# Hybrid decoder step on eight cores: second logits and value products nearer to the first, sums of probabilities spread, first head's keys fetched early

## The chip, the cores and the metric

The kernel runs on the 8 cores of one Trainium2 chip. Each core computes its own 256 of the 2048 prompt positions and one of the 8 sampled sequences; the cores exchange nothing. The metric is the device time of the slowest core, in microseconds (us). Engines are named as in the profile: PE (matrix products), PEld (its weight loads), DVE (vector), ACT (scalar), POOL (GpSimd), SP (issues most of the DMAs).

## The reference

One layer of a hybrid decoder, in float32, cut to what matters here:

```python
p = x @ w_in                                  # q | k | v | forget-gate logits | pooling channels
logf = log_sigmoid(f_logit + b_f)             # per head
s = q . k * HEAD_DIM**-0.5 + qc[t] - kc[s]    # qc, kc: cumulative sums of logf
att = softmax(where(causal, s, -1e30)) . v    # 8 heads of 64
pool = windows of 2/4/8/16 positions, mean minus token, mapped and scaled
x1 = LayerNorm(ALPHA * x + concat(att, pool) @ w_out)
x2 = LayerNorm(ALPHA * x1 + ConvFFN(x1))      # gelu(gate) * val with a causal width-3 conv
```

The prompt has 2048 positions and no past; each sampled sequence has 8 new positions and a paged cache of 8192 keys and values, whose pages are gathered through a page table.

## The kernel before, in words

Every float32 operand of a product is split into a rounded part (`_hi`) and the rest (`_lo`), and three products (hi by hi, hi by lo, lo by hi) are added up. ACT rounds, DVE or POOL makes the rest. Every engine has its own program in a fixed order; a step waits on counters that other engines raise.

**Stage one** (`stage_project`, names that begin with `A_`) walks the list `ITEMS` of 60 slots k. In each slot PE projects one piece of prompt values (j below 4) or keys (j from 4), and beside it works on the sampled sequence: slots 0 to 24 turn the cached keys and make its logits, slots 31 to 57 (`PV_AT` to `NEW_PV_AT` - 1) multiply its probabilities by cached values (`times_v`, line 536), 64 pieces `tau` in all. The values come by gathers that POOL issues (line 1166) into a ring of four; ACT rounds each (`values_high`, line 721), DVE makes the rest (`values_rest`, line 968), in the slot before the one that uses it. DVE also takes the maximum off the logits (`less_top`), sums the exponentials (`partial_sum`, line 962, four sums at slots 30 to 33; `total`, line 1004, at slot 35) and makes the rest of the probabilities (`probs_rest`, line 973). The rows `aug`, which carry the gates' cumulative sums into the attention's products, are made at slots 53 to 58 (`GATES_AT` on) and stored to memory, as are the prompt's keys (`sc_k`) and values (`sc_v`).

**Stage two** (`stage_attention`, `B_`) is the prompt's attention. SP, PE, ACT, DVE and POOL each go on from stage one into it without a barrier. Ahead of the loop PE makes two of four value tiles that are left over (`tail_chunk`), 16 chunks; the other 16 chunks are spread over the first `TAIL_STEPS` = 14 steps. Then come steps t. A step holds up to three things on PE, in this order: first logits of pair t of key tiles (`logits(1, t)`: lines 1336 and 1337, four products), second logits of pair t - `LAG` (the same with the negated maximum added), and value products of pair t - `PV_LAG` (lines 1382 to 1384, six products). There are 8 pairs to a head and 8 heads, so 64 pairs, and 64 + 19 = 83 steps. DVE takes the maximum of each first logits; ACT takes the exponential of each second logits and rounds it; POOL makes the rest.

A head's maximum has a way of its own. First logits of head h are steps 8h to 8h + 7. At the end of step 8h + 8 PE turns the maximum (line 1355), DVE reduces it to a column, at the end of step 8h + 9 PE turns that into a row (line 1361), in step 8h + 10 ACT and DVE split it (`mrow`, lines 1452 and 1513), and SP sends its two parts into the queries' array by two small DMAs (line 1293). The first of the head's second logits, in step 8h + `LAG`, waits for both (`m_in`). None of these places depends on `LAG`.

SP's queue in stage two, per head: the `mrow` DMAs of head h, then keys of head h + 2 (each half waits until second logits have freed its buffer), values, and a block of `w_out`. Keys of a half come as a `ka` part, a `kb` part and the `aug` rows (line 1251). For heads 0 to 2 only the first 64 partitions of `ka` are filled from memory, and POOL copies them to the other 64 (`twin`, line 1612).

**Stage three** (`C_`) is output projection, norms and the feed-forward part, behind a barrier; the change does not touch it.

Of the kernel before, what the change touches and what calls it, by code (L numbers as in the profile page):

```python
# [150 lines left out]
def stage_project(nc, io, sc, keep, ctx):  # L151
# [9 lines left out]
    NEW_PV_AT = PV_AT + V_SLOTS  # L161
    CHUNK = 8
# [40 lines left out]
    with ExitStack() as banks:  # L203
# [5 lines left out]
        late_at = m.at  # L209
# [28 lines left out]
        cs, ch = m.alias("cs", [P, 2, P], F32, late_at), m.alias("ch", [P, 4, P], F32R, late_at + 8 * P)  # L238
# [95 lines left out]
        def sync(sp):  # L334
# [43 lines left out]
            sp.dma_start(io["pool_prompt"], ut[:, :, MAXW + QC - (MAXW - 1):]).then_inc(s["stored"], 16)  # L378
# [239 lines left out]
        def scalar(act):  # L618
# [173 lines left out]
        def vector(dve):  # L792
# [287 lines left out]
            for k, (gi, j) in enumerate(ITEMS):  # L1080
# [29 lines left out]
                if SPREAD_AT + 2 <= k < SPREAD_AT + 2 + CHUNKS // 2:  # L1110
                    partial_sum(k - SPREAD_AT - 2)
# [3 lines left out]
                if k == PV_AT + 4:  # L1115
                    total()
# [55 lines left out]
def stage_attention(nc, io, sc, keep, ctx):  # L1172
    PAIRS = TILES // 2
    STEPS = H * PAIRS
    LAG, PV_LAG = 15, 19
# [16 lines left out]
    TAILS, TAIL_STEPS = 4, 14  # L1192
# [10 lines left out]
    with ExitStack() as banks:  # L1203
        m = Mem(nc, ctx, "B", keep["at"], keep["mix_at"], banks)
        ident, identb, causal, hmask, q_hi, q_lo, e = (keep[n] for n in ("ident", "identb", "causal", "hmask", "q_hi", "q_lo", "e"))
        ka, kb = m.sb("ka", [P, KB, SEQ], F32R), m.sb("kb", [P, KB, SEQ], F32R)
# [27 lines left out]

        def sync(sp):
            def load_k(h, half):
# [41 lines left out]
            load_k(0, 1)  # L1278
# [34 lines left out]
        def tensor(pe):  # L1313
            def logits(kind, i):
                h, p, n = i // PAIRS, i % PAIRS, turn[kind, i]
                b = h % KB
                if kind == 1 and p % (PAIRS // 2) == 0:
                    half = p // (PAIRS // 2)
                    pe.wait_ge(k_in[b][half], 48 + 64 * (h // KB))
# [11 lines left out]
                for a in range(2):  # L1331
# [4 lines left out]
                    nc.tensor.matmul(out, ka[:, b, keys], qa[:, h, cols], start=True, stop=False, skip_group_check=True)  # L1336
                    last = nc.tensor.matmul(out, kb[rows, b, keys], qb[rows, h, cols], start=False, stop=not masked,  # L1337
# [65 lines left out]
            pe.wait_ge(s["q_aug"], 16)  # L1403
# [175 lines left out]
        def gpsimd(pool):  # L1579
# [18 lines left out]

            pool.wait_ge(keep["sampled_put"], 1)
# [5 lines left out]
            def twin(h, half):  # L1605
                keys = slice(half * HALF, (half + 1) * HALF)
                pool.wait_ge(k_in[h][half], 48)
                if h or half:
                    pool.wait_ge(s["twin_done"], 2 * h + half)
                else:  # L1610
                    pool.wait_ge(s["between_set"], 1)
                nc.gpsimd.tensor_copy(ka[HD:P, h, keys], ka[0:HD, h, keys]).then_inc(s["twin_done"], 1)  # L1612
# [538 lines left out]
def build(nc, io, sc):  # L2151
    with ExitStack() as outer:
# [17 lines left out]
                                  ("own_stored", 16 * 2), ("stored", 16 * 6), ("aug_stored", 16 * 10))  # L2170
# [117 lines left out]
```

## Time and profile before

| what | value |
|---|---|
| runs shown | 762.37, 764.0, 765.26 us; median 764.0 |
| profiled execution | 760.87 us, its slowest core's span 758.8 us (2.07 us lie around it) |
| spans of cores 0 to 7 | 758.6, 745.0, 752.9, 756.3, 758.8, 753.7, 754.1, 757.2 us |
| PE busy on core 4, the page's core | 689.9 us, 91% of the span |
| stage one on core 4 | to 343.7 us |
| attention's steps on core 4 | from 354.06 us to about 494.7 us |
| stage three on core 4 | from 500.9 us |

PE is busy for 91% of the span, so what is to be read is its idle time: where it waits, for whom, and what the granted clock is behind the wait. The page shows core 4; cores 0 and 4 are the slowest and differ in where they wait.

### The profile page before, as it was taken

The numbers are of one execution on the slowest core, as the hardware profiler recorded it, in microseconds if no ns is written. First come the engines' busy times: TensorE is split into PE (matmuls) and PEld (weight loads), VectorE is DVE, ScalarE is ACT, GpSimd is POOL, SyncE is SP. The second block draws the span as 40 slices with busy tenths as digits, with TensorE's granted clock in tenths as the row PEclk, the third lists the DMA queues.
The fourth block names the chain that finished last, engine by engine and source line by source line (L and its number), as shares of the span: only waits on it lengthen the run. The fifth ranks groups of instructions, "written<-read, shape, count | busy, mean of one in ns | idle before, by whom it ended". The sixth has DMA issues, their size and how long they took to land. (4 is left out here: it accounts for less than half of the span.)

```text
span 758.8 us, 14168 instructions; the slowest of 8 cores (745.0 to 758.8 us)
## 1 busy us (share of the span) xinstructions
PE 689.9 (91%) x5341; PEld 665.8 (88%) x5341; DVE 490.0 (65%) x864; ACT 378.2 (50%) x728; POOL 291.1 (38%) x408
## 2 busy tenths in 40 slices
PE   3999999999989896997989999969599999999992
PEld 3989999999979895987889999959499999999991
DVE  3656757677686463564736765668779999847515
ACT  4346545343435353322245556736388778745312
POOL 0126222221013232201256667605759676541033
PEclk9999999999999998898999999979899999999997
DMA  8979797876468978528887877041356555327401
GB/s 243 249 225 215 230 255 200 236 190 178 152 183 239 271 221 247 172 94 184 251 271 214 229 198 261 29 170 65 142 161 199 185 178 173 135 83 262 157 2 57
DMA packets 74871, 140.50 MB, mean 185 GB/s; under 512 B 8940, under 2 KB 50444, under 8 KB 74804
## 3 DMA queue, kind: packets, MB, share of 16 engines
q1 hardware_dynamic: 65508, 105.78, 46.1%
q0 software_dynamic: 9296, 33.82, 16.4%
q8 instruction: 43, 0.70, 0.4%
q14 instruction: 24, 0.20, 0.1%
HBM read 115.60 MB, written 23.96 MB: 184 GB/s over the span
## 5 line engine op out<-in xcount | busy, mean ns | idle before, releaser
L146 PE MATMUL C_ps_all<-C_x_hi,C_u_hi 128*128 128x266 f32 x352 | 101.4, 288 | 8.9 <-POOL C_x_lo L2114 8.9
L148 PE MATMUL C_ps_all<-C_x_hi,C_u_lo 128*128 128x266 f32 x352 | 101.2, 287 | 0.0
L147 PE MATMUL C_ps_all<-C_x_lo,C_u_hi 128*128 128x266 f32 x352 | 101.0, 287 | 0.0
L1166 POOL DMA_INDIRECT A_cache<-cache_v,A_idx x32 | 35.4, 1105 | 122.0 <-PE A_ps_o L537 109.5
L1336 PE MATMUL B_ps_l<-B_qa,B_ka 128*128 128x258 f32 (+2 forms) x256 | 72.1, 305 | 9.4 <-POOL B_ka L1612 4.4
L146 PE MATMUL A_ps_a<-A_x_hi,A_wk_hi 128*128 128x256 f32 (+1 forms) x256 | 75.5, 295 | 1.0 <-DVE A_kst L853 1.0
L146 PEld LDWEIGHTS C_ps_all<-C_x_hi,C_u_hi 128*128 128x128 f32 x352 | 67.1, 191 | 9.3 <-issue 9.3
L147 PE MATMUL A_ps_a<-A_x_lo,A_wk_hi 128*128 128x256 f32 (+1 forms) x256 | 73.8, 288 | 0.0
L148 PE MATMUL A_ps_a<-A_x_hi,A_wk_lo 128*128 128x256 f32 (+1 forms) x256 | 73.7, 288 | 0.0
L146 PE MATMUL A_ps_b<-A_wv_hi,A_x_hi 128*128 128x264 f32 (+1 forms) x240 | 70.6, 294 | 2.4 <-DVE A_wv_lo L820 1.7
L1590 POOL TENSOR_TENSOR B_p_lo<-B_p,B_p_hi 128x516 fp32r<-128x516 f32 x45 | 58.2, 1296 | 37.7 <-ACT B_p_hi L1441 37.7
L1166 POOL DMA_INDIRECT A_cache<-cache_k,A_idx x32 | 31.9, 996 | 100.2 <-PE A_ps_t L486 68.6
L148 PE MATMUL A_ps_b<-A_wv_hi,A_x_lo 128*128 128x264 f32 (+1 forms) x240 | 68.7, 286 | 0.0
L147 PE MATMUL A_ps_b<-A_wv_lo,A_x_hi 128*128 128x264 f32 (+1 forms) x240 | 68.6, 286 | 0.0
L1337 PE MATMUL B_ps_l<-B_qb,B_kb 68*128 68x258 f32 (+5 forms) x256 | 68.3, 290 | 0.0
L147 PEld LDWEIGHTS C_ps_all<-C_x_lo,C_u_hi 128*128 128x128 f32 x352 | 67.4, 191 | 0.0
L148 PEld LDWEIGHTS C_ps_all<-C_x_hi,C_u_lo 128*128 128x128 f32 x352 | 67.1, 191 | 0.0
L1984 DVE TENSOR_TENSOR C_u_lo<-C_u_raw,C_u_hi 128x1024 fp32r<-128x1024 f32 x44 | 58.6, 1331 | 10.6 <-ACT C_u_hi L1845 10.6
L1336 PEld LDWEIGHTS B_ps_l<-B_qa,B_ka 128*128 128x128 f32 x256 | 50.6, 198 | 10.9 <-issue 4.6
L936 DVE TENSOR_TENSOR A_kt_lo<-A_ps_t,A_kt_hi 128x512 fp32r<-128x512 f32 x64 | 41.2, 685 | 26.5 <-ACT A_kt_hi L697 26.4
L968 DVE TENSOR_TENSOR A_cv_lo<-A_cache,A_cv_hi 128x1024 fp32r<-128x1024 f32 x32 | 38.8, 1222 | 25.0 <-ACT A_cv_hi L721 25.0
L1429 ACT ACTIVATE B_p<-B_ps_l 128x516 f32<-128x516 f32 x56 | 33.7, 602 | 39.6 <-PE B_ps_l L1337 34.4
(301 smaller groups left out, 2288.3 us busy)
## 6 DMA issues: line engine op xcount, KB each, us to landing
C_u_raw<-w_up_t SPq DMA_DIRECT2D x44, 512.0 KB, 4.6
C_wd_raw<-w_down_t SPq DMA_DIRECT2D x16, 704.0 KB, 5.7
sc_v<-A_vst SPq DMA_DIRECT2D x12, 768.0 KB, 6.5
sc_k<-A_kst SPq DMA_DIRECT2D x16, 512.0 KB, 3.8
A_x_raw<-x_prev SPq DMA_DIRECT2D x7, 1024.0 KB, 12.2
B_ka<-sc_k SPq DMA_DIRECT2D x26, 256.0 KB
B_va<-sc_v SPq DMA_DIRECT2D x8, 768.0 KB, 7.2
B_vl<-sc_v SPq DMA_DIRECT2D x8, 768.0 KB, 8.9
```

The lines of the kernel that those rows point to most:

```text
L146: nc.tensor.matmul(out, a_hi, b_hi, start=first, stop=False)
L147: nc.tensor.matmul(out, a_hi, b_lo, start=False, stop=False)
L148: return nc.tensor.matmul(out, a_lo, b_hi, start=False, stop=last)
L936: nc.vector.tensor_tensor(kt_lo[:, tau % 2, :], ps_t[:, tau % 2, :], kt_hi[:, tau % 2, :].bitcast(F32), ALU.subtract)\
L968: nc.vector.tensor_tensor(cv_lo[:, b, :], cache[:, b, :], cv_hi[u % VR][:, :].bitcast(F32), ALU.subtract)\
L1166: pool.indirect_dma_start(cache[:, load % RING, :], None, src, bass.IndirectOffsetOnAxis(ap=idx[:, u:u + 1], axis=0))\
L1336: nc.tensor.matmul(out, ka[:, b, keys], qa[:, h, cols], start=True, stop=False, skip_group_check=True)
L1337: last = nc.tensor.matmul(out, kb[rows, b, keys], qb[rows, h, cols], start=False, stop=not masked, skip_group_check=True)
L1429: last = nc.scalar.activation(p_all[:, i % RA, :, :], ps_l[:, n % BANKS, :, 0:QC], ACT.Exp, scale=SCALE)
L1590: last = nc.gpsimd.tensor_tensor(p_lo[:, i % RP, :, :], p_all[:, i % RA, :, :], p_hi[:, i % RP, :, :].bitcast(F32), ALU.subtract)
L1984: nc.vector.tensor_tensor(u_lo[:, n % UR, :, :], u_raw[:, n % UR, :, :], u_hi[:, n % UR, :, :].bitcast(F32), ALU.subtract)\
```

## The change

It has four parts. (1) `LAG` goes from 15 to 12, `PV_LAG` from 19 to 16, and the 16 chunks of left-over values are spread over 11 steps in place of 14. (2) The four partial sums move from slots 30 to 33 to slots 35, 37, 39 and 41, and `total` from slot 35 to slot 43. (3) The first half of head 0's keys is fetched in stage one, at slot 54, and the second half ahead of the `aug` rows; their place in memory was that of the weights `wv1`, so `ka` and `kb` become three buffers each, and the gates' `cs` and `ch` move onto `ut`, whose store therefore counts on `own_stored`. Head 0's two `aug` row loads now count on `q_aug`, for which PE waits ahead of its first step (48 in place of 16). (4) POOL copies the first half (`twin(0, 0)`) ahead of its waits for stage one's end.

```diff
+    SUMS_AT = PV_AT + 4
...
+                if k == GATES_AT + 1:
+                    sp.wait_ge(s["b1_out"], TILES + 1)
+                    keep["load_first_keys"](0)
...
-                if SPREAD_AT + 2 <= k < SPREAD_AT + 2 + CHUNKS // 2:
-                    partial_sum(k - SPREAD_AT - 2)
+                for c in range(CHUNKS // 2):
+                    if k == SUMS_AT + 2 * c:
+                        partial_sum(c)
...
-                if k == PV_AT + 4:
+                if k == SUMS_AT + CHUNKS:
                     total()
...
-    LAG, PV_LAG = 15, 19
+    LAG, PV_LAG = 12, 16
...
-    TAILS, TAIL_STEPS = 4, 14
+    TAILS, TAIL_STEPS = 4, 11
...
+        def load_first_keys(half):
+
+            keys = slice(half * HALF, (half + 1) * HALF)
+            if half == 0:
+                nc.sync.wait_ge(keep["stores"]["k_stored0"], 16 * (HALF // OWN + 1))
+            else:
+                nc.sync.wait_ge(keep["stores"]["k_stored0"], dict(keep["stage_a_stores"])["k_stored0"])
+            nc.sync.dma_start(ka[0][0:HD, keys].bitcast(F32), sc["k"][0, 0:HD, keys]).then_inc(k_in[0][half], 16)
+            nc.sync.dma_start(kb[0][0:HD, keys].bitcast(F32), sc["k"][2, 0:HD, keys]).then_inc(k_in[0][half], 16)
...
-                sp.dma_start(kb[HD:BOTH, b, keys].bitcast(F32), sc["aug"][h, 4:10, keys]).then_inc(k_in[b][half], 16)
+                sp.dma_start(kb[b][HD:BOTH, keys].bitcast(F32), sc["aug"][h, 4:10, keys]).then_inc(k_in[b][half] if h else s["q_aug"], 16)
...
-            sp.wait_ge(keep["last_done"], keep["last_n"])
-            sp.wait_ge(keep["stores"]["k_stored0"], stores["k_stored0"])
-            load_k(0, 0)
+            load_first_keys(1)
             sp.wait_ge(keep["stores"]["aug_stored"], stores["aug_stored"])
             load_rows(0, 0)
             sp.dma_start(qb[HD:AUG, :, :].bitcast(F32), sc["aug"][:, 0:4, SEQ - QC:].rearrange("h k t -> k h t")).then_inc(s["q_aug"], 16)
             load_rows(0, 1)
-            load_k(0, 1)
+            sp.wait_ge(keep["last_done"], keep["last_n"])
...
-                    pe.wait_ge(k_in[b][half], 48 + 64 * (h // KB))
+                    pe.wait_ge(k_in[b][half], (48 if b else 32) + 64 * (h // KB))
...
-            pe.wait_ge(s["q_aug"], 16)
+            pe.wait_ge(s["q_aug"], 48)
...
+            twin(0, 0)
+            pool.wait_ge(s["twin_done"], 1)
             pool.wait_ge(keep["sampled_put"], 1)
```

## Rows read from the trace of the kernel before

**Rows 1.** PE's waits on core 4: line, releaser: us in total, times, longest us

```profile
PE A_ps_o L536 <- DVE A_cv_lo L968: 10.8, 5, 3.7
PE B_ps_l L1336 <- POOL B_ka L1612: 4.4, 1, 4.4
PE B_ps_l L1336 <- DMA B_kb<-sc_aug: 3.7, 3, 2.5
PE B_ps_l L1336 <- DMA B_qb<-B_mrow: 1.3, 1, 1.3
```

**Rows 2.** The same view of core 0

```profile
PE B_ps_l L1336 <- DMA B_qb<-B_mrow: 2.6, 1, 2.6
PE B_ps_l L1336 <- DMA B_kb<-sc_aug: 2.1, 3, 1.1
```

**Rows 3.** Timeline of core 4, DVE: start us, us, what, [idle before <-releaser]

```profile
218.85 1.92 DVE L962 TENSOR_REDUCE A_parts<-A_st 128x64 f32<-128x1024 f32 x1
220.69 1.22 DVE L968 TENSOR_TENSOR A_cv_lo<-A_cache,A_cv_hi 128x1024 fp32r<-128x1024 f32 x1
...
242.00 1.22 DVE L968 TENSOR_TENSOR A_cv_lo<-A_cache,A_cv_hi 128x1024 fp32r<-128x1024 f32 x1 [1.48 <-ACT A_cv_hi L721]
```

**Rows 4.** Timeline of core 4, PE, stage one's value products

```profile
221.96 0.50 PE L536 MATMUL A_ps_o<-A_cv_hi,A_pr 128*128 128x512 f32 x1 [2.39 <-DVE A_cv_lo L968]
...
235.59 0.50 PE L536 MATMUL A_ps_o<-A_cv_hi,A_pr 128*128 128x512 f32 x1 [0.42 <-DVE A_cv_lo L968]
```

**Rows 5.** Windows of core 4: us, busy (and instructions) by engine, clock, DMA, GB/s

```profile
222.00:228.00 6.00, 6.00 (x32) 5.74 (x33) 3.77 (x6) 0.92 (x3) 0.22 (x1) 0.72 0.97 297
319.00:322.00 3.00, 3.00 (x24) 2.83 (x23) 2.07 (x5) 1.25 (x3) 0.32 (x1) 1.00 0.94 297
352.80:359.60 6.80, 5.54 (x26) 5.57 (x27) 2.08 (x3) 0.00 (x0) 2.89 (x3) 0.50 1.04 221
390.30:393.70 3.40, 3.40 (x18) 3.31 (x18) 0.70 (x1) 1.11 (x2) 0.38 (x1) 0.51 1.04 277
400.20:400.40 0.20, 0.20 (x4) 0.20 (x3) 0.00 (x0) 0.11 (x1) 0.01 (x1) 1.00 0.04 5
474.00:486.00 12.00, 11.55 (x95) 11.06 (x93) 7.25 (x14) 10.31 (x21) 8.48 (x10) 1.00 0.15 45
```

**Rows 6.** Timeline of core 4, SP's issues in stage two

```profile
347.72 0.30 SPq L1251 DMA_DIRECT2D B_kb<-sc_aug  x1
...
398.13 1.49 SPq L1293 DMA_DIRECT2D B_qb<-B_mrow  x2
```

**Rows 7.** Timeline of core 4, POOL: the copy of head 0's keys

```profile
352.58 1.03 POOL L1612 CAST B_ka<-B_ka 64x1024 fp32r<-64x1024 f32 x1 [8.76 <-DMA B_kb<-sc_aug]
```

**Rows 8.** Timeline of core 4, PE in stage two

```profile
354.06 0.56 PE L1336 MATMUL B_ps_l<-B_qa,B_ka 128*128 128x258 f32 x1 [4.39 <-POOL B_ka L1612]
...
365.19 0.44 PE L1355 MATMUL B_ps_m<-K_ident,B_top 128*128 128x128 f32 x2 [0.16 <-DVE B_top L1504]
...
368.94 0.28 PE L1336 MATMUL B_ps_l<-B_qa,B_ka 128*128 128x258 f32 x1
...
373.66 0.39 PE L1336 MATMUL B_ps_l<-B_qa,B_ka 128*128 128x258 f32 x1 [1.30 <-DMA B_qb<-B_mrow]
...
390.17 0.42 PE L1336 MATMUL B_ps_l<-B_qa,B_ka 128*128 128x258 f32 x1 [2.53 <-DMA B_kb<-sc_aug]
...
393.18 0.63 PE L1355 MATMUL B_ps_m<-K_ident,B_top 128*128 128x128 f32 x2
...
400.21 0.28 PE L1336 MATMUL B_ps_l<-B_qa,B_ka 128*128 128x258 f32 x1
```

**Rows 9.** Timelines of core 0 (first row) and core 1, PE in stage two

```profile
354.14 0.55 PE L1336 MATMUL B_ps_l<-B_qa,B_ka 128*128 128x258 f32 x1 [4.05 <-DMA B_qb<-sc_aug]
...
354.54 0.44 PE L1355 MATMUL B_ps_m<-K_ident,B_top 128*128 128x128 f32 x2 [0.16 <-DVE B_top L1504]
...
362.54 0.39 PE L1336 MATMUL B_ps_l<-B_qa,B_ka 128*128 128x258 f32 x1 [0.83 <-DMA B_qb<-B_mrow]
```

More of the change, by code:

```diff
@@ L208, in stage_project @@
         wk_lo = m.alias("wk_lo", [P, DC, AW], F32R, w_at)
-        late_at = m.at
+        late_at = keep["first_keys_at"] = m.at
         wv1_raw, wv1_hi = m.sb("wv1_raw", [P, DC, 264]), m.sb("wv1_hi", [P, DC, 264], F32R)
@@ L269, in stage_project @@
         cbias = m.sb("cbias", [P, TAUS, H])
+        ut_at = m.at
         ut = m.sb("ut", [P, G, MAXW + QC])
+        cs, ch = m.alias("cs", [P, 2, P], F32, ut_at), m.alias("ch", [P, 4, P], F32R, ut_at + 8 * P)
         at = m.at
@@ L377, in sync @@
             sp.dma_start(io["pool_sample"], us[:, :, NT:]).then_inc(s["stored"], 16)
-            sp.dma_start(io["pool_prompt"], ut[:, :, MAXW + QC - (MAXW - 1):]).then_inc(s["stored"], 16)
+            sp.dma_start(io["pool_prompt"], ut[:, :, MAXW + QC - (MAXW - 1):]).then_inc(s["own_stored"], 16)
             sp.wait_ge(s["slf_done"], 1)
@@ L716, in values_high @@
                 if u == 0:
-                    act.wait_ge(s["own_stored"], 32)
+                    act.wait_ge(s["own_stored"], 48)
                     act.wait_ge(s["qk_done"], BATCHES)
@@ L1039, in gate_sums @@
                 dve.wait_ge(s["late_in"], 48)
+                dve.wait_ge(s["own_stored"], 48)
                 nc.vector.tensor_scalar(cs[:, 0, :], ps_t[:, 1, 0:P], 1.0 / SCALE, None, ALU.mult)
@@ L1205, in stage_attention @@
         ident, identb, causal, hmask, q_hi, q_lo, e = (keep[n] for n in ("ident", "identb", "causal", "hmask", "q_hi", "q_lo", "e"))
-        ka, kb = m.sb("ka", [P, KB, SEQ], F32R), m.sb("kb", [P, KB, SEQ], F32R)
+        ka = [None] + [m.sb(f"ka{b}", [P, SEQ], F32R) for b in range(1, KB)]
+        kb = [None] + [m.sb(f"kb{b}", [P, SEQ], F32R) for b in range(1, KB)]
+        assert m.at <= keep["first_keys_at"]
+        m.at = keep["first_keys_at"]
+        ka[0], kb[0] = m.sb("ka0", [P, SEQ], F32R), m.sb("kb0", [P, SEQ], F32R)
         va1, vl1 = m.sb("va1", [P, TILES, VW], F32R), m.sb("vl1", [P, TILES, VW], F32R)
@@ L1233, in tail_bank @@
             return (ps_o if i % 2 else ps_m)[:, 0:256].rearrange("p (b a d) -> p b a d", b=2, a=2)[:, :, a, :]
+        def load_first_keys(half):
[6 more added lines that the diff above has]
+            nc.sync.dma_start(kb[0][0:HD, keys].bitcast(F32), sc["k"][2, 0:HD, keys]).then_inc(k_in[0][half], 16)
+        keep["load_first_keys"] = load_first_keys
         def sync(sp):
@@ L1240, in load_k @@
                 hi, lo = (sc["k"][h // 4 * 4 + 2 * part + h // 2 % 2, rows, keys] for part in range(2))
-                sp.dma_start(ka[0:HD, b, keys].bitcast(F32), hi).then_inc(k_in[b][half], 16)
+                sp.dma_start(ka[b][0:HD, keys].bitcast(F32), hi).then_inc(k_in[b][half], 16)
                 if h >= KB:
-                    sp.dma_start(ka[HD:P, b, keys].bitcast(F32), hi).then_inc(k_in[b][half], 16)
-                sp.dma_start(kb[0:HD, b, keys].bitcast(F32), lo).then_inc(k_in[b][half], 16)
+                    sp.dma_start(ka[b][HD:P, keys].bitcast(F32), hi).then_inc(k_in[b][half], 16)
+                sp.dma_start(kb[b][0:HD, keys].bitcast(F32), lo).then_inc(k_in[b][half], 16)
                 if h:
@@ L1335, in logits @@
                     masked = j >= TILES - 3
-                    nc.tensor.matmul(out, ka[:, b, keys], qa[:, h, cols], start=True, stop=False, skip_group_check=True)
-                    last = nc.tensor.matmul(out, kb[rows, b, keys], qb[rows, h, cols], start=False, stop=not masked,
+                    nc.tensor.matmul(out, ka[b][:, keys], qa[:, h, cols], start=True, stop=False, skip_group_check=True)
+                    last = nc.tensor.matmul(out, kb[b][rows, keys], qb[rows, h, cols], start=False, stop=not masked,
                                             skip_group_check=True)
@@ L1597, in rest, with twin @@
                 last.then_inc(s["lo_done"], 1)
+            def twin(h, half):
+                keys = slice(half * HALF, (half + 1) * HALF)
+                pool.wait_ge(k_in[h][half], 48 if h else 32)
+                if h or half:
+                    pool.wait_ge(s["twin_done"], 2 * h + half)
+                    pool.wait_ge(s["between_set"], 1)
+                nc.gpsimd.tensor_copy(ka[h][HD:P, keys], ka[h][0:HD, keys]).then_inc(s["twin_done"], 1)
+            twin(0, 0)
+            pool.wait_ge(s["twin_done"], 1)
             pool.wait_ge(keep["sampled_put"], 1)
@@ L1604, in gpsimd @@
             last.then_inc(s["between_set"], 1)
[L1605 to L1612, printed above, removed]
             for h in range(KB):
-                for half in range(2):
+                for half in range(h == 0, 2):
                     twin(h, half)
```

3 lines of the change are left out of this document (1 added, 2 removed).

## The prediction, made before the changed kernel ran

> **What bounds the kernel now.** PE is busy for 91% of core 4's span, so I read the waits of PE first, then the windows (is the clock full behind a wait?), then the timelines of whoever ended the wait. In the drain of the attention PE runs 95 matmuls in 12 us with 11.55 us busy [rows 5]: a step there is PE's work, not somebody's delay. The change leaves PE's instructions as they are. 83 steps become 80, but each product is still made once; three fewer steps bring nothing by themselves. So the sum has two kinds of terms: waits of PE, and stretches with a low granted clock. On core 4 the waits that the change touches are 10.8 us for the rest of the values, 4.4 for POOL's copy of head 0's keys, 3.7 for `aug` rows and 1.3 for a max row [rows 1]; on core 0 there are 2.1 and 2.6 of the last two [rows 2].
>
> **Spread sums (part 2).** Four reduces of about 2 us lie on DVE ahead of `values_rest` [rows 3]. The rest at 220.69 follows directly on one of them and PE, which needs it, waits 2.39 us at 221.96 [rows 4]. Without that reduce the rest would come 1.92 us earlier, and its forerunners too: the wait goes, -2.4. Behind it the clock stands at 0.72 from 222 to 228 [rows 5]; if that follows from the wait, 6 x 0.28 = 1.7 comes back. The four sums then stand two slots apart. At slot 35 a sum (1.92) takes the place of the total (0.8), and there PE already waits 0.42 at 235.59 [rows 4]: some of the 1.1 is covered, +0.3. At slot 37 DVE has 1.48 of idle time ahead of the rest at 242.00 [rows 3], 0.4 less than the sum takes: +0.4. The slots behind have waits for gathered values ahead of them, which cover a sum: +0.1. New waits: +0.8. What is left of the 10.8, 10.8 - 2.4 - 0.4 = 8.0 us in three waits, stands behind gathered values, and the DMA share is 0.94 to 0.97 there [rows 5]: where a transfer sets the pace, PE that comes earlier waits longer. Bounds 0 and the whole gain of 3.3; I take +1.0, since a ring of four lets gathers start earlier too. Sum: -2.4 - 1.7 + 0.8 + 1.0 = **-2.3** (-3.3 to 0).
>
> **Early keys (part 3) beside the gathers.** Two transfers of 256 KB at slot 54, about 318 us, come among the last gathers, at a DMA share of 0.94 and 297 GB/s [rows 5]. 0.5 MB by that rate is 1.7 us of transfer, in a stretch in which four gathers are ahead: 0, at most +1. SP and POOL have nothing else there that PE needs.
>
> **Entry of stage two (parts 3 and 4).** Before, the chain is: `aug` rows issued at 347.72 [rows 6], landed 352.58, POOL's copy 1.03 [rows 7], PE at 354.06, after 4.39 of waiting [rows 8]. The copy was the last link, and it now lies earlier: 354.06 - 352.58 = 1.5 us to be gained, it seems. But PE now waits for three transfers (`q_aug` 48): rows of half 0, the queries' rows, rows of half 1. On core 0 PE waits for the queries' rows already, until 354.14 [rows 9], though the copy was done: those rows land as late as the copy ends. The third transfer is issued behind the second, and the bytes ahead of it on SP's queue are what they were less one half of the keys (0.5 MB, some 2 us by 221 GB/s [rows 5]), which go out early. What is late next is thus the queries' rows and the rows of half 1. Bounds -1.4 (the copy gone) and +1.0 (a transfer more to wait for); I take **+0.5**.
>
> **Head 0's max row (part 1).** This step has no other work of PE to cover it. The turn of head 0's maximum is at 365.19, its second logits at 373.66 after 1.30 of waiting [rows 8]: 8.5 us from turn to use, and 362.54 - 354.54 = 8.0 on core 1 [rows 9]. That is the length of the chain turn, reduce, row, split, DMA. Before, PE has first logits of steps 9 to 14 and the tail chunks spread among them inside these 8.5 us. With `LAG` = 12 it comes to the place after step 12's first logits, which end at 368.94 + 0.48 = 369.4 [rows 8], 4.2 us after the turn; the tail chunks of steps 11 to 13 now come in the steps before, most of them ahead of the turn. The wait is 8.0 - 4.2 = 3.8 in place of 1.3: **+2.5** (2.0 to 3.0). Behind waits of 2.39 and 2.53 the clock stood at 0.72 and 0.51 [rows 5]; a dip of 3.4 us at half clock costs 1.7: **+1.7** (0 to 3.4).
>
> **Waits for keys (part 1).** PE waits 2.53 at 390.17 for the `aug` rows of head 3 [rows 8], 3.7 in three places on core 4 [rows 1] and 2.1 on core 0 [rows 2]. SP can fetch these keys only when second logits have freed the buffer; these come three steps earlier against the first logits, and a full step is 14 products of 11.55 / 95 = 0.12 us [rows 5], so 3 x 1.7 = 5.1 us; that is over the longest wait, and the wait goes: -3.7. The clock behind it, 0.51 from 390.3 to 393.7 [rows 5], gives back 3.4 x 0.49 = 1.7. **-5.4** on core 4, **-2.1** on core 0 (no such dip there).
>
> **Max rows of heads 1 to 7 (part 1), the term that decides.** Turn, row, split and DMA stand in steps 8h + 8 to 8h + 10 whatever `LAG` is. Head 2: turn at 393.18 [rows 8], SP issues the two parts at 398.13 [rows 6], their packets move at 400.2 to 400.4 (5 GB/s in that window is about 1 KB, on an otherwise quiet set of queues) [rows 5]; 7.1 us. PE comes to the place of step 28's second logits, where it will need them, at 400.21 [rows 8]: 7.0 us after the turn. So the packets themselves move when PE is there, and head 0's 8.0 to 8.5 us from turn to use shows that the chain up to PE's release is longer than up to 7.1. The steps between are PE's own work and don't get longer. A wait of 0.1 to 1.5 us per head (7.1 - 7.0; 8.5 - 7.0); head 0's case is on busier queues, and head 2 starts with no other traffic, so I take the middle and a little more, 1.0. Before, the same 5.1 us of three more steps covered it, and no such wait shows for heads 1 to 7 [rows 1]. Seven heads: **+7.0** (0.7 to 10.5). Waits this short I cost without a dip of the clock. The value products also move by three steps and stay four behind the second logits: 0.
>
> The Trainium skill, page "DMA: Bandwidth & Descriptors", section "Anatomy of one DMA — SWDGE (gpsimd) path", gives a DMA a fixed part of about 2.0 us for setup and completion, however small it is. By that an estimate: the second part is issued by 398.13 + 1.49 = 399.6 at the latest, done at 401.6, 1.4 us late; from a middle issue at 398.9, 0.7 late; seven heads would cost 5 to 10 us in place of 7.0. The trace agrees so far that 2.1 us lie between the issue at 398.13 and the packets at 400.2 [rows 5, 6]; when PE is released, no row shows for this head.
>
> **Sum.** Core 4: -2.3 + 0 + 0.5 + 2.5 + 1.7 - 5.4 + 7.0 = +4.0. Core 0: -2.3 + 0.5 + 2.5 + 1.7 - 2.1 + 7.0 = +7.3. Core 0's span is 758.6, core 4's 758.8, so core 0 becomes the slowest: 765.9, +7.1. I take +6.5, since two cores so near swap places by small things. The profiled execution is 758.8 + 2.07 = 760.87, the median 764.0 lies 3.1 above; the change is put on the median: 764.0 + 6.5 = **770.5**.
>
> **Rivals.** *The rows come in time.* If PE is released as soon as the packets move, and the chain is 7.0 us or less from turn to release, heads 1 to 7 cost nothing. For it: 7.1 against 7.0 is a near thing, and the queue is quiet. Against it: head 0's 8.0 and more. It gives +7.1 - 7.0 = +0.1, about 764. *Everything lands well.* The rows are in time, the entry gains its 1.4 (1.9 less than forecast), stage one keeps 3.3 (1.0 more), and head 0's dip does not come (1.7 less): 0.1 - 4.6 = -4.5, about 759.5. For it: the copy is really the last link on core 4. Against it: core 0's wait for the queries' rows. *The wait for the max row is long, on the slow side.* In each head the row is 1.5 us late, as for head 0 (10.5 in place of 7.0), because keys of head h + 2, which are now fetched three steps earlier, share the queues with it; it decides from the point at which the keys' packets are on the move at the row's issue. 764 + 7.1 + 3.5 = 774.6, and with a gather that takes all of stage one's gain (+2.3) 777. For it: SP issues the keys straight behind the previous row, and the buffer is free earlier. Against it: the DMA share of 0.04 at 400.2. *That the early keys do not bring PE's start forward* is in the forecast.
>
> **How the numbers follow.** Forecast 0.52 (767 to 773), rows in time 0.23 (about 763 to 765), everything lands well 0.17 (758 to 760.2), late rows 0.08 (774 to 777). About 0.5% of 764.0 is what a measurement of this kernel can tell from no change: 760.2 and 767.8 are the bounds. Slower 0.52 + 0.08 = 0.60, same 0.23, faster 0.17. The range for 8 in 10 takes in forecast, rows in time, late rows and the upper edge of the fast case: 760 to 777; the forecast alone has 767 to 773.
>
> **What would show it.** Among PE's waits, one for the max row in each of the 8 heads, about 3.8 us for head 0 and 1.0 for the others; no wait for the `aug` rows of later heads; line 536 without its wait near 222 us and a full clock behind it; PE's first attention step as long after stage one as before, released by `aug` rows in place of POOL. The prediction is wrong if the waits for the max row of heads 1 to 7 are absent or a few tenths, or if their place is taken by waits of ACT or DVE that PE then shows as waits for free buffers.

## The result, and the profile after

Over 19 runs each, the changed kernel took 772.88 us in the median and the kernel before 764.43. In some executions of either kernel the cores of one die run at a lower clock from start to end; the medians contain these, every ratio leaves them out, and since the profile of `x4_sums` below fell on one, only its ratio is tabled. The ratio is 1.0076, 95% interval 1.0048 to 1.0104. On the 764.0 of the forecast that is 764.0 x 1.0076 = 769.8 us: slower, 0.7 us under the 770.5 that stood on record, and inside 760 to 777. How that sum came about is another matter, and most of what follows.

The line numbers shift: 1336, 1293, 1251, 1612 and 536 of before are 1357, 1314, 1274, 1626 and 541 now. Spans and mean granted clocks of three cores of the profiled execution; the slowest is now core 7, where core 0 and 4 had been:

```profile
core 0: 755.5 us, clock 0.964
...
core 4: 756.2 us, clock 0.965
...
core 7: 766.7 us, clock 0.963
```

Which core is last changes from one execution to the next, since stage one ends 8 to 11 us apart on the eight of them. So the stages are compared in the mean of all cores of the one profiled execution. From PE's timelines: stage one ends with the last product that writes an `A_` bank, the attention reaches from the first first logits to the end of the last value product.

| mean of 8 cores, us | before | after | change |
|---|---|---|---|
| stage one | 339.2 | 336.7 | -2.5 |
| from there to the attention | 9.6 | 9.2 | -0.3 |
| attention | 141.0 | 148.8 | +7.8 |
| interval behind it and stage three | 264.8 | 264.6 | -0.2 |

Stage one is the least certain of the four. Nine kernels of this document share the changed kernel's, and it ends at 336.6 to 340.4 us in them, 337.9 in the mean; the kernel before and `x2_lag12only`, which share the other, have 339.2 and 340.7. So some 2 us are gained, less than the 3.8 us by which executions of the same stage one differ.

PE's waits on core 0 (line, releaser: us in total, times, longest), to be held against [rows 2]:

```profile
PE B_ps_l L1357 <- DMA B_qb<-B_mrow: 7.2, 4, 3.7
PE A_ps_o L541 <- DVE A_cv_lo L973: 6.2, 5, 3.0
...
PE B_ps_l L1357 <- issue: 3.3, 1, 3.3
```

The waits for keys are gone on this core, those for max rows went from 2.6 us to 7.2. In PE's timeline of core 0 they are at head 0, head 3 and head 5:

```profile
358.30 0.28 PE L1358 MATMUL B_ps_l<-B_qb,B_kb 68*128 68x258 f32 x1
362.27 0.58 PE L1357 MATMUL B_ps_l<-B_qa,B_ka 128*128 128x258 f32 x1 [3.69 <-DMA B_qb<-B_mrow]
...
411.91 0.39 PE L1357 MATMUL B_ps_l<-B_qa,B_ka 128*128 128x258 f32 x1 [0.52 <-DMA B_qb<-B_mrow]
...
445.57 0.41 PE L1357 MATMUL B_ps_l<-B_qa,B_ka 128*128 128x258 f32 x1 [2.52 <-DMA B_qb<-B_mrow]
```

What stands behind the first of them is the larger loss. Windows of core 0 (us, busy by engine, clock, DMA share, GB/s):

```profile
360.00:362.00 2.00, 0.00 (x0) 0.00 (x0) 0.66 (x1) 0.00 (x0) 0.00 (x0) 0.62 0.23 70
362.00:374.00 12.00, 11.72 (x54) 11.45 (x55) 4.46 (x9) 5.15 (x9) 5.13 (x4) 0.50 0.63 219
374.00:376.00 2.00, 2.00 (x17) 1.55 (x17) 0.52 (x1) 1.25 (x3) 0.31 (x1) 0.97 0.00 0
...
394.00:395.00 1.00, 1.00 (x11) 1.00 (x11) 0.97 (x3) 0.52 (x3) 1.00 (x1) 1.00 0.03 9
...
434.00:436.00 2.00, 2.00 (x19) 2.00 (x19) 1.53 (x3) 1.45 (x4) 1.43 (x2) 1.00 1.02 417
436.00:442.00 6.00, 6.00 (x52) 5.42 (x50) 4.71 (x8) 3.19 (x7) 3.64 (x4) 1.00 1.00 215
442.00:444.00 2.00, 1.05 (x9) 0.84 (x8) 1.33 (x3) 0.89 (x3) 1.41 (x2) 1.00 0.21 52
```

From 362 to 374 PE is busy for 11.72 of 12 us and works at the lower level all that time (0.50, 1.2 in place of 2.4 GHz); six us of work are done in twelve. In windows of 1 us behind head 0's wait, over the eight cores, PE ran at half clock for 11.3 us in the mean after (10.2 to 12.4), and for 3.0 before (0 to 9.9). The last four rows are for heads 2 and 5: at 394 the queues are quiet (0.03), from 434 to 442 they are full, and from 442 to 444 the share is 0.21.

So the attention's +7.8 is: head 0's wait 4.07 in place of 1.97 (+2.1), half clock behind it (11.3 - 3.0) / 2 = +4.2, waits for the rows of heads 1 to 7 +2.5 (6.6 in all less 4.07; before 0), waits for keys 0.9 in place of 2.8 (-2.0); together +6.8. To the remaining 1.0 belong other stretches at half clock, as behind head 5's 2.52: 3.1 us to a core in place of 1.3, which costs +0.9.

In stage one, PE's wait at 222 us is gone and the clock is full there, against 0.72 in [rows 5]; window of core 4:

```profile
222.00:228.00 6.00, 6.00 (x48) 5.81 (x47) 4.03 (x5) 3.27 (x7) 1.38 (x2) 1.00 0.96 273
```

At the entry, SP's issues, POOL's copies and PE's first step on core 4 (three timelines, for [rows 6], [rows 7] and [rows 8]):

```profile
334.14 0.49 SPq L1274 DMA_DIRECT2D B_kb<-sc_aug  x1
334.67 0.30 SPq L1297 DMA_DIRECT2D B_qb<-sc_aug  x1
335.01 0.30 SPq L1274 DMA_DIRECT2D B_kb<-sc_aug  x1
```

```profile
312.15 1.04 POOL L1626 CAST B_ka<-B_ka 64x1024 fp32r<-64x1024 f32 x1 [4.90 <-DMA B_kb<-sc_k]
338.28 1.03 POOL L1626 CAST B_ka<-B_ka 64x1024 fp32r<-64x1024 f32 x1 [8.60 <-DMA B_kb<-sc_k]
```

```profile
340.29 0.36 PE L1357 MATMUL B_ps_l<-B_qa,B_ka 128*128 128x258 f32 x1 [3.31 <-issue]
```

The copy of the first half is done 28 us ahead. PE starts 340.29 - 334.14 = 6.15 us after the issue of the first rows, where it was 354.06 - 347.72 = 6.34: the copy is off the path. That the rows of half 1, issued 0.87 later, have taken its place follows from their place in SP's queue and from the wait for 48; the view names no releaser for the 3.31 us (`issue`), so it is not shown.

### The profile page after: what moved, and what is told of

Same layout as the page of the kernel before. It is cut to its first block and busy times, and to the rows that moved or that the text cites. A ratio compares the mean times of both kernels' runs of the same rounds, so it can differ in the third digit from the quotient of the medians.

```text
span 766.7 us, 14160 instructions; the slowest of 8 cores (755.2 to 766.7 us)
## 1 busy us (share of the span) xinstructions
PE 696.7 (91%) x5341; PEld 670.8 (87%) x5341; DVE 488.2 (64%) x861; ACT 379.6 (50%) x728; POOL 298.4 (39%) x408
## 5 line engine op out<-in xcount | busy, mean ns | idle before, releaser
L1357 PE MATMUL B_ps_l<-B_qa,B_ka 128*128 128x258 f32 (+2 forms) x256 | 77.6, 323 | 12.4 <-DMA B_qb<-B_mrow 7.3
L1173 POOL DMA_INDIRECT A_cache<-cache_v,A_idx x32 | 38.9, 1214 | 109.7 <-PE A_ps_o L542 97.1
L1611 POOL TENSOR_TENSOR B_p_lo<-B_p,B_p_hi 128x516 fp32r<-128x516 f32 x48 | 62.1, 1294 | 45.1 <-ACT B_p_hi L1462 45.1
L146 PE MATMUL A_ps_a<-A_x_hi,A_wk_hi 128*128 128x256 f32 (+1 forms) x256 | 73.9, 289 | 1.0 <-DVE A_kst L858 1.0
L1358 PE MATMUL B_ps_l<-B_qb,B_kb 68*128 68x258 f32 (+5 forms) x256 | 72.8, 304 | 0.0
L147 PE MATMUL A_ps_a<-A_x_lo,A_wk_hi 128*128 128x256 f32 (+1 forms) x256 | 72.1, 281 | 0.0
L148 PE MATMUL A_ps_a<-A_x_hi,A_wk_lo 128*128 128x256 f32 (+1 forms) x256 | 72.0, 281 | 0.0
L2006 DVE TENSOR_TENSOR C_u_lo<-C_u_raw,C_u_hi 128x1024 fp32r<-128x1024 f32 x44 | 60.2, 1368 | 12.9 <-ACT C_u_hi L1867 12.9
L1357 PEld LDWEIGHTS B_ps_l<-B_qa,B_ka 128*128 128x128 f32 x256 | 54.5, 213 | 15.2 <-DMA B_qb<-B_mrow 9.0
L1515 DVE TENSOR_TENSOR B_acc<-B_acc,B_ps_l 128x516 f32<-128x516 f32 x48 | 33.0, 689 | 42.7 <-PE B_ps_l L1358 33.4
```

The source lines that it names most:

```text
L146: nc.tensor.matmul(out, a_hi, b_hi, start=first, stop=False)
L147: nc.tensor.matmul(out, a_hi, b_lo, start=False, stop=False)
L148: return nc.tensor.matmul(out, a_lo, b_hi, start=False, stop=last)
L1173: pool.indirect_dma_start(cache[:, load % RING, :], None, src, bass.IndirectOffsetOnAxis(ap=idx[:, u:u + 1], axis=0))\
L1357: nc.tensor.matmul(out, ka[b][:, keys], qa[:, h, cols], start=True, stop=False, skip_group_check=True)
L1358: last = nc.tensor.matmul(out, kb[b][rows, keys], qb[rows, h, cols], start=False, stop=not masked, skip_group_check=True)
```

## The experiments

Twelve kernels, each with five rounds against the kernel before. The theory at this point (A): the nearer second logits cost all of it, through head 0's row and clock; the other parts gain some 2.8 us. Table of all, in means of the 8 cores of the profiled execution; "half clock" is the time at half clock behind head 0's wait (stretches that begin behind a later wait are left out), "last gathers" the waits of line 541 (536) after 312 us.

| kernel | ratio to before (95%) | stage one | attention | head 0's wait | half clock | last gathers |
|---|---|---|---|---|---|---|
| before | 1 | 339.2 | 141.0 | 1.97 | 3.0 | 0 |
| after | 1.0076 (1.0048 to 1.0104) | 336.7 | 148.8 | 4.07 | 11.3 | 1.2 |
| x1_lag15 | 0.9983 (0.9955 to 1.0010) | 338.1 | 142.3 | 0.1 | 0 | 1.3 |
| x2_lag12only | 1.0083 (1.0056 to 1.0110) | 340.7 | 147.8 | 4.60 | 10.5 | 0 |
| x3_cover | 1.0044 (0.9995 to 1.0093) | 336.9 | 145.8 | 1.97 | 2.5 | 1.8 |
| x4_sums | 0.9959 (0.9938 to 0.9981) | | | | | |
| x5_lag13cover | 1.0000 (0.9964 to 1.0036) | 339.2 | 142.4 | 1.42 | 2.9 | 1.1 |
| x6_lag14cover | 0.9973 (0.9940 to 1.0007) | 337.5 | 139.5 | 0.89 | 1.3 | 1.5 |
| x7_wout | 1.0009 (0.9983 to 1.0034) | 336.6 | 146.0 | 4.03 | 10.2 | 1.4 |
| x8_lag13_wout | 0.9981 (0.9957 to 1.0006) | 338.5 | 140.2 | 1.22 | 0.9 | 1.4 |
| y1_lag14_wout | 0.9930 (0.9901 to 0.9960) | 340.4 | 136.8 | 0.79 | 0.4 | 1.7 |
| y2_nokeys | 0.9896 (0.9854 to 0.9939) | 334.6 | 139.8 | 1.99 | 3.0 | 0 |
| y3_lag15_wout | 0.9923 (0.9897 to 0.9950) | 336.9 | 138.5 | 0.1 | 0 | 1.4 |
| y4_late_keys | 0.9862 (0.9811 to 0.9912) | 336.3 | 136.9 | 1.05 | 1.7 | 0 |

### The parts alone

`x1_lag15`, the changed kernel with the old distances:

```diff
-    LAG, PV_LAG = 12, 16
+    LAG, PV_LAG = 15, 19
-    TAILS, TAIL_STEPS = 4, 11
+    TAILS, TAIL_STEPS = 4, 14
```

> Parts 2 to 4 alone: the changed kernel with the second logits 15 and the value products 19 steps behind and the left-over chunks over 14 steps, as before. Theory A (the nearer second logits cost all of it, the other parts gain): the attention's steps, 141.0 us in the mean of the cores before and 148.8 in the changed kernel, come back to 140 to 142; stage one stays at about 336.7 (339.2 before); ratio to the kernel before 0.995 to 0.998. Rival B (the early keys and the moved copy spoil the attention): it stays near 148 and the ratio near 1.007. Rival C (the 2.5 us in stage one are the spread of gathers between executions): attention 141, stage one within 1 us of before, ratio 1.000.

`x2_lag12only`, the kernel before with

```diff
-    LAG, PV_LAG = 15, 19
+    LAG, PV_LAG = 12, 16
-    TAILS, TAIL_STEPS = 4, 14
+    TAILS, TAIL_STEPS = 4, 11
```

> Part 1 alone: the kernel before with 12, 16 and 11 in place of 15, 19 and 14. Theory A: head 0's wait for its max row is about 3.7 us on every core with a stretch of 10 us or more at half clock behind it, heads 3 and 5 wait up to 2.5 us; attention 147 to 150 us, stage one as before (339), ratio 1.009 to 1.012. Rival B: attention near 141, ratio 1.000.

`x4_sums`, the kernel before with

```diff
-                if SPREAD_AT + 2 <= k < SPREAD_AT + 2 + CHUNKS // 2:
-                    partial_sum(k - SPREAD_AT - 2)
+                for c in range(CHUNKS // 2):
+                    if k == PV_AT + 4 + 2 * c:
+                        partial_sum(c)
-                if k == PV_AT + 4:
+                if k == PV_AT + 4 + CHUNKS:
                     total()
```

> Part 2 alone: the kernel before with the four sums at slots 35, 37, 39 and 41 and the total at 43. Theory A: PE's wait of 2.4 us near 222 us and the low clock behind it are gone, stage one 2 to 3 us shorter in the mean of the cores (339.2 before), attention 141, ratio 0.996 to 0.998. Rival C (gathers give the time back): the wait is gone but stage one ends within 1 us of before, ratio 1.000.

The distance alone gives 1.0083 and 147.8 us of attention, the ratio just under the expected 1.009, and without it the attention is at 142.3 and the ratio at 0.9983, both a little above what was expected: theory A holds and B falls. PE's waits on core 4 of `x2_lag12only`:

```profile
PE B_ps_l L1336 <- DMA B_qb<-B_mrow: 7.3, 4, 5.3
PE B_ps_l L1336 <- POOL B_ka L1612: 3.6, 1, 3.6
PE B_ps_l L1336 <- DMA B_kb<-sc_aug: 0.7, 2, 0.5
```

The sums alone give 0.9959, so C falls for them: the gathers do not take it back. The ratio alone carries this. In the trace PE's wait near 222 us is gone on all cores, but on cores 0 to 3 stage one ends at 338.1 us in the mean, where it was 339.1, less than the 2 to 3 us that were expected. But sums and early keys together give 0.9983, no more than the sums, and that was not expected. The early keys do two things. With 15 steps head 0's row is in time (0.1 in place of 1.97), and steps 0 to 20 take 24.7 us in place of 27.8. Then the keys of head 3 are late: they are waited for 2.1 us in the mean (1.0 before) and the clock falls; steps 20 to 36 take 36.6 in place of 33.1. PE's timeline and a window of core 4 of `x1_lag15`:

```profile
375.86 0.58 PE L1357 MATMUL B_ps_l<-B_qa,B_ka 128*128 128x258 f32 x1 [2.09 <-DMA B_kb<-sc_aug]
```

```profile
376.00:380.00 4.00, 4.00 (x19) 3.91 (x20) 0.78 (x2) 1.11 (x2) 0.82 (x1) 0.50 1.00 312
```

And they cost something in stage one, which the last experiment takes up.

### Head 0's wait and the clock

`x3_cover`, the changed kernel with the left-over chunks of the last tile put where head 0's chain needs cover:

```diff
-        left = (TAILS - 2) * DC
-        return range(2 * DC + min(t, TAIL_STEPS) * left // TAIL_STEPS, 2 * DC + min(t + 1, TAIL_STEPS) * left // TAIL_STEPS)
+        if t <= PAIRS:
+            return range(2 * DC + min(t, 7) * DC // 7, 2 * DC + min(t + 1, 7) * DC // 7)
+        at = PAIRS + 1
+        return range(3 * DC + min(t - at, 4) * DC // 4, 3 * DC + min(t + 1 - at, 4) * DC // 4)
```

> The changed kernel with the last tile's 8 chunks in steps 9 to 12, between head 0's turn and its second logits (3 of them lay there). Five chunks of 0.36 us are 1.8 us of cover. Theory A (head 0's wait and the clock behind it are most of the cost): the wait falls from 3.7 to about 1.9, the stretch at half clock behind it from 13.7 us to at most 4, attention from 148.8 to 140 to 143 us, ratio to before 0.998 to 1.001. Rival D (the long stretch at half clock has another cause, the thin steps 12 to 15): it stays, attention 146 to 147, ratio 1.005.

The wait falls as expected, to 1.97 us, and on six of the eight cores no stretch at half clock follows; on core 1 and 3, whose waits are 2.37 and 2.83, it is still 10 us. Steps 0 to 20 are 4.65 us shorter. That shows head 0's wait to be the cause of the long stretch, and not the thin steps alone (D). The attention misses the range, 145.8 in place of 140 to 143: the waits at heads 3 and 5 remain, those for keys grow from 0.9 to 1.4, and steps 20 to 63 take 89.6 us in place of 87.9. The ratio, 1.0044, is nearer to D's 1.005 than to A's 0.998 to 1.001, and its interval overlaps that of the changed kernel, so in the total no gain is shown. PE's timeline of core 0:

```profile
359.96 0.39 PE L1359 MATMUL B_ps_l<-B_qa,B_ka 128*128 128x258 f32 x1 [1.47 <-DMA B_qb<-B_mrow]
```

### Why heads 3 and 5, and not 2, 4 and 6

SP's timeline of core 0 after, a pass of head 2 and the pass of head 4 with the row of head 5 behind it:

```profile
393.15 1.49 SPq L1314 DMA_DIRECT2D B_qb<-B_mrow  x2
...
424.92 1.48 SPq L1314 DMA_DIRECT2D B_qb<-B_mrow  x2
426.45 0.49 SPq L1264 DMA_DIRECT2D B_ka<-sc_k  x1
...
433.10 0.35 SPq L1327 DMA_DIRECT2D K_wo_raw<-w_out_t  x1
440.83 1.47 SPq L1314 DMA_DIRECT2D B_qb<-B_mrow  x2
```

With 12 steps the buffers are free when SP comes to them, so a whole pass, 1.6 MB of keys, 1.5 of values and 0.5 of output weights, goes out within 8.2 us and is on the move until 442 (share 1.00 above). Head 5's row is issued into it at 440.83 and PE goes on at 445.57, 4.74 us later; head 2's, issued at 393.15 on quiet queues, lets PE go on at 395.70, 2.55 later. Theory E: the bulk holds the row. `x7_wout` takes the weights out of the passes:

```diff
-                sp.dma_start(keep["wo_raw"][:, h, :, :], io["w_out_t"][h]).then_inc(keep["wo_in"], 16)
+                for n in {H - 2: range(4), H - 1: range(4, H)}.get(h, ()):
+                    sp.dma_start(keep["wo_raw"][:, n, :, :], io["w_out_t"][n]).then_inc(keep["wo_in"], 16)
```

> The changed kernel with the 0.5 MB blocks of the output weights taken out of the passes of heads 0 to 5 and fetched behind the max rows of heads 6 and 7, four each. Theory E (heads 3 and 5 wait because the bulk of the pass before, 1.6 MB of keys, 1.5 of values and 0.5 of weights issued at once, is still in flight when the row is sent): their excess falls from 0.9 and 1.3 us to 0.3 or less, steps 36 to 63 together from 56.3 to 53.5 to 54.5 us; head 0's wait and its stretch at half clock stay; attention 146 to 147, ratio 1.003 to 1.006. Rival F (they are late for the order of work on DVE, ACT or SP): no change, 56 us and ratio 1.007.

Head 3's row is in time on all cores (0.1 to 0.2 late, as head 2's), head 5's on six; it is still 1.8 and 2.7 late on core 0 and 4, so its mean misses the expected 0.3. Steps 36 to 63 take 53.9 us in place of 56.3, and head 0's stretch stays: F falls, and E holds for head 3. The ratio came out lower than expected, 1.0009. The two us behind the issue of head 3's row on core 2, and PE's step there, in the changed kernel, and the two us in `x7_wout`:

```profile
414.80:416.80 2.00, 2.00 (x18) 1.85 (x17) 1.94 (x3) 1.19 (x5) 1.29 (x1) 1.00 0.73 152
```

```profile
419.03 0.39 PE L1357 MATMUL B_ps_l<-B_qa,B_ka 128*128 128x258 f32 x1 [0.72 <-DMA B_qb<-B_mrow]
```

```profile
415.70:417.70 2.00, 2.00 (x19) 1.96 (x18) 1.94 (x3) 1.19 (x5) 1.30 (x1) 1.00 0.02 7
```

The share falls from 0.73 to 0.02, and PE goes on 2.55 us after the issue (418.24 - 415.69) in place of 4.19 (419.03 - 414.84). The Trainium skill, page "DMA: Bandwidth & Descriptors", section "Queues, rings and completion order", says of an issuing engine's transfers that each DMA engine takes their descriptors in the order of the ring. The delays from issue to PE in the changed kernel, 2.57 to 5.89 us for head 3's row on the eight cores against 2.55 to 2.63 for head 2's, agree with a row that stands behind the bulk on SP's queue. Sending the row by another queue was not tried.

For head 5 the bulk need not be the only cause. On core 0 of the changed kernel the share is 0.21 from 442 to 444, and PE still goes on only at 445.57. The DMA queues in these two us (queue, kind: packets, MB, share of the 16 engines):

```profile
q1 hardware_dynamic: 48, 0.07, 13.9%
q14 instruction: 2, 0.02, 4.1%
q8 instruction: 1, 0.02, 3.3%
```

The profile lists packets of the kind `instruction`, 8 or 16 KB each, apart from those of the kernel's own DMAs: loads of the program, by their name. The row has twelve packets of 172 bytes; by the trace ten have started by 443.00 and the last two at 443.79 and 443.83, as a 16 KB packet of the program ends that lasted from 442.74 to 443.80. In the changed kernel program packets lie between the issue of head 5's row and PE's step on all eight cores, and between the issue of head 3's row and its last packet on none. In `x7_wout` they are left at head 5 on cores 0, 1 and 4. On 0 and 4, the late ones, the row's last packet comes 2.91 and 3.40 us after the issue, 0.02 behind the end of a 16 KB program packet; on the five cores without one 2.17 to 2.25. The queues on core 4, from the issue at 434.89 to the row's last packet, PE's step there, and the queues on core 7, one of the five, from the issue at 445.90 to PE's step at 448.50:

```profile
q8 instruction: 1, 0.02, 2.3%
q1 hardware_dynamic: 33, 0.02, 2.2%
```

```profile
439.96 0.39 PE L1358 MATMUL B_ps_l<-B_qa,B_ka 128*128 128x258 f32 x1 [2.51 <-DMA B_qb<-B_mrow]
```

```profile
q1 hardware_dynamic: 24, 0.00, 0.7%
```

So `x7_wout` moved the program packets against head 5's row as well as the bulk, and how much of that head's wait belongs to which stays open; no run moves these loads alone. Head 0's row shares the case: its last packet comes 2.3 to 3.7 us after the issue although no bulk is on the move, on seven of eight cores directly behind an 8 KB program packet.

### One and two steps more

`x5_lag13cover` and `x6_lag14cover` are `x3_cover` with 13 and 17, and 14 and 18 steps (the second's edit; the first has 13, 17):

```diff
-    LAG, PV_LAG = 12, 16
+    LAG, PV_LAG = 14, 18
```

> The changed kernel with the last tile's chunks in steps 9 to 12 and the second logits 13 and value products 17 steps behind. Theory A (one step more covers the rows of heads 1 to 7, a step being 1.6 to 1.7 us and the rows of heads 3 and 5 about 0.9 and 1.3 late in the mean): waits for max rows of heads 1 to 7 gone but for a tenth here and there, head 0's at 1.3 us (1.8 with 12, less the 0.5 us of one more step's first logits), no long stretch at half clock behind it; attention 140 to 142 us (145.8 with 12), ratio to before 0.995 to 0.998. Rival G (the keys of head 3 take the place: they were waited for 2.1 us and a dip with 15): attention 143 to 145, ratio 1.000.

> The same with 14 and 18. Theory A: no wait for max rows of heads 1 to 7, head 0's 0.8 us; waits for keys of head 3 in between (0.2 us with 12, 2.1 with 15), about 1 us; attention 140 to 142.5, ratio 0.995 to 0.999. Rival G: keys wait 2 us and the clock falls behind it, attention 143, ratio 0.999 to 1.001.

`x8_lag13_wout` adds the edit of `x7_wout` to the first, `y1_lag14_wout` to the second, and `y3_lag15_wout` to `x1_lag15`:

> Chunks in steps 9 to 12, 13 and 17 steps, and the output weights fetched in the last two passes. Theories A and E together: waits for keys under 0.5 us each, rows in time, head 0's wait 1.3 us; attention 138.5 to 140.5, ratio 0.991 to 0.996. If the weights' transfers only move the load to where the feed-forward part's weights start, the interval behind the attention (5.96 us) or stage three (258.6) grows by 1 us or more.

> The changed kernel with 14 and 18 steps, the last tile's chunks in steps 9 to 12 and the output weights fetched in the last two passes: what the runs so far point to. Theories A and E: head 0's wait 0.5 to 1 us with no dip on most cores, no row of heads 1 to 7 late, waits for keys under 0.5 us each; attention 137.5 to 139.5 us, ratio to before 0.992 to 0.996. Rival H (stage one's gathers set the slowest core, and the attention's gain does not show in the total): ratio 0.997 to 1.000.

> Parts 2 to 4 with 15 and 19 steps and the left-over chunks over 14, and the output weights fetched in the last two passes. Theory E: the keys of head 3, waited for 2.1 us with a dip of the clock when 1.3 MB of weights and values were ahead of them, come sooner; wait under 1.5 us, steps 20 to 36 from 36.6 to 33 to 35 us, attention 139 to 141, ratio 0.994 to 0.997. Rival (these keys are late because second logits free their buffer late): the wait stays at 2 us, attention 142, ratio 0.998.

With 13 steps nearly all rows of heads 1 to 7 come in time, as expected. The attention is 142.4, above the expected 142, since keys of heads 4 and 6 are still waited for (up to 1.4 us), three cores run 6.8 to 9.8 us at half clock behind head 0's wait, and a fourth 6.8 behind a wait of 2.47 for head 1's row; the ratio of 1.0000 misses. With 14 steps it is 139.5, a little better than expected, and the ratio is in the range. The weights' move is worth 2.2, 2.7 and 3.9 us of attention with 13, 14 and 15 steps, and stage three grows by no more than 0.3 us over before; with 13 the ratio (0.9981) misses the expected 0.991 to 0.996 though the attention (140.2) does not. With 14 and with 15 attention and ratio are the expected ones or better, though in `y3_lag15_wout` the keys of head 3 are still waited for by 2.0 to 2.65 us on three cores.

### The early keys, with and without

`y2_nokeys` is the kernel before with the spread sums, 14 and 18 steps, the chunks in steps 9 to 12 and the weights in the last passes:

> The same without the early keys (parts 3 and 4 of the change undone). If the early keys take head 0's keys out of the way of its max row (with 15 steps the first 20 steps took 24.7 us with them and 27.7 without), head 0's wait is 1 to 2 us longer than with them, attention 139 to 141, ratio 0.2 to 0.4% above its twin; stage one the same within 1 us. If they are worth nothing: both the same within 0.2%, as the two runs with 15 steps (0.998 with, 0.996 without) rather say.

The attention is as expected: 139.8 against 136.8, head 0's wait 1.99 against 0.79. The total is not: 0.9896 against 0.9930. In every kernel that fetches keys at slot 54 PE waits 1.1 to 1.8 us in the mean for the last gathered values, in the others with stages in the table it does not. PE's timeline of core 0 after:

```profile
318.44 0.50 PE L541 MATMUL A_ps_o<-A_cv_hi,A_pr 128*128 128x512 f32 x1 [1.89 <-DVE A_cv_lo L973]
```

`y4_late_keys` is `y1_lag14_wout` with the fetch four slots later:

```diff
-                if k == GATES_AT + 1:
+                if k == GATES_AT + 5:
                     sp.wait_ge(s["b1_out"], TILES + 1)
                     keep["load_first_keys"](0)
```

> The kernel with 14 and 18 steps, the chunks in steps 9 to 12 and the output weights in the last two passes, with the first half of head 0's keys fetched at slot 58 in place of 54, behind the last gathers. In every run with the early keys PE waits 1.2 to 1.7 us (mean of the cores) for gathered values after 312 us, and 0 in the kernel before and in the run without them. Theory K (0.5 MB among the last gathers holds these back): that wait falls from 1.66 to 0.3 or less, stage one is about 1.3 us shorter for it, attention stays at 136 to 137.5, ratio to before 0.988 to 0.992. Rival L (the wait is there because PE comes to these slots earlier, whatever lies beside the gathers): 1.3 us or more of it stay, ratio 0.993. If the keys come too late for slot 58, POOL's copy is late and the interval from stage one to the attention grows from 9.4 by 1 us or more.

The wait is gone on all eight cores, the interval to the attention is 9.2 and the attention 136.9: K holds, L falls. SP's timeline of core 0 shows the fetch behind the gathers and still ahead of the gates' rows:

```profile
322.29 0.50 SPq L1255 DMA_DIRECT2D B_ka<-sc_k  x1
322.83 0.91 SPq L1256 DMA_DIRECT2D B_kb<-sc_k  x1
```

The ratio is 0.9862, 0.9811 to 0.9912, from few runs: faster than both kernels. Against `y1_lag14_wout` the intervals overlap a little, so what the four slots bring to the total is not settled; the wait is. Stage one ends 4.1 us earlier than there, and the wait is only 1.7 of these; the rest lies within the spread between executions.

## Why the prediction came out as it did

**The whole.** The sign, the place (the attention) and the size were right, but the size is luck: the rows of heads 1 to 7 were put 4.5 us too high and the clock behind head 0's wait 2.5 too low, and smaller errors of either sign came on top. Forecast against measured, in the mean of the cores:

| term | forecast | measured |
|---|---|---|
| stage one, with the early keys | -2.3 | -2.5 (one execution) |
| entry | +0.5 | -0.3 |
| head 0's wait | +2.5 | +2.1 |
| half clock behind it | +1.7 | +4.2 |
| rows of heads 1 to 7 | +7.0 | +2.5 |
| keys with their dips | -5.4 on core 4, -2.1 on core 0 | -2.0 in waits |
| other stretches at half clock | 0 | +0.9 |

**"Max rows of heads 1 to 7 (part 1), the term that decides"** is the step that failed most. The place of PE was right, 7.0 us after the turn, and so was the lower bound: head 2 of core 0 turns at 388.49 and PE goes on at 395.70, 7.2 us, as 7.1 - 7.0 said. The 1.0 us taken came from head 0's 8.0 to 8.5, and head 0's queues are full of keys and values; for a head with quiet queues the quiet row was the nearer one. The forecast named that difference and then took the middle. Even heads cost 0.1 each. What there is at heads 3, 5 and 7 (about 0.9, 1.3 and 0.5) is, for 3 and in part for 5, the rival of late rows: its mechanism, keys that go out straight behind the previous row, is what `x7_wout` shows for head 3. At head 5 loads of the program, which no rival named, come in as well; no run parts the two. Head 7's 0.5 comes in the drain, where PE is at its place 5.2 to 5.3 us after the turn in place of 7.2, and no run was made for it. The estimate by the fixed part of about 2.0 us (the Trainium skill, page "DMA: Bandwidth & Descriptors", section "Anatomy of one DMA — SWDGE (gpsimd) path"), 0.7 late per head, was too long as well for a row on quiet queues: counted from the middle of the issue, 393.15 + 0.75, PE went on 1.8 us later, and 0.1 late. That section is on transfers that GpSimd issues; this row goes out by SP.

**"a dip of 3.4 us at half clock costs 1.7"** was too small: 11.3 us at half clock behind a wait of 4.07. The rows used for it were waits of 2.39 and 2.53, and the forecast itself had 3.8 for head 0. The nearest row by length was the entry, 4.39 of waiting with 0.50 over 6.8 us [rows 5], and that stood in the rows without being used as the bound. Measured at +4.2 us, the term lies above even the upper bound of 3.4.

**"Early keys (part 3) beside the gathers ... 0, at most +1"**: 1.2 to 1.7 us on PE, as `y4_late_keys` shows. The step saw that the queues were full (0.94) and priced 0.5 MB at 1.7 us, and then let four gathers of cover take it away.

**"Spread sums"** held: the wait at 222 and the low clock behind it went (core 2 has both again at 230 us), new waits up to 260 us came to +1.2 (0.8 forecast). The waits for gathers up to 312 us, which were to take +1.0 back, were 3.6 us in place of 4.8; `x2_lag12only`, whose stage one is unchanged, has 6.3, so a change of 1 us can't be read from one execution. The 1.2 behind them is the early keys' doing.

**Entry**: that the copy gives no gain was right, and the rows of half 1 as the next to be late fit, though no view names them; the value taken was 0.8 too high. **Keys**: core 0's waits went, core 4 still waits 2.7 us, 2.2 of it for head 6's keys, which leave with the bulk. **"core 0 becomes the slowest"** missed: its span fell by 3.1 us and core 7 became last. Two spans of one execution say little of which core is last in the next.

## What to carry to other kernels

Where a chain (turn, reduce, row, DMA) ends beside other work that is exactly as long, price it from a row with the same load on the queues, and count what the change lets loose on them: buffers that come free earlier send everything at once, and the small transfer that decides goes behind it. Look for loads of the program beside it too. A wait of some us on PE costs again what the clock does behind it, so measure that stretch at the longest wait at hand. And when a change nets out slower, take its parts apart: here the sums were good as they were, the early keys four slots later, the distance at 14, and with the chunks and the weights moved all of it gains 1.4% (0.9 to 1.9).

## What the runs showed of the hardware

Behind head 0's wait PE ran at half clock for 9.1 to 12.4 us on all 24 cores of the three kernels in which that wait was 3.5 to 5.4 us, though it was busy nearly all of that time; after waits of 0.4 to 3.0 us it was anything between nothing and 10.2, and nearly equal waits differed (2.34 us and nothing on one core of `y2_nokeys`, 2.30 us and 10.2 on the next). What decides it between such waits is open. A row sent by two DMAs of 1 KB let PE go on 2.55 to 2.63 us after the first issue on quiet queues (head 2 of the changed kernel) and 2.57 to 5.89 behind 3.6 MB (head 3). Packets that load the program take up to 1.84 us for 16 KB there (`x7_wout`, core 0, behind 446.50), and a row's last packet came directly behind one, 0.7 to 1.2 us later than on the cores without.
